# Stick-breaking attention of a decoder layer: values summed by parts, with a multiply-add scan

**Trace summary.** How to read it: one execution, slowest core, us unless ns; L and a number is a source line. 1 busy time by engine, 2 the same in 40 slices (tenths; PEclk the granted TensorE clock), 3 DMA queues, 4 the chain that set the end, 5 groups by cost and what they waited for, 6 DMA issues and landing times.

```text
span 2003.4 us, 25305 instructions
## 1 busy us (share of the span) xinstructions
PE 1965.0 (98%) x9321; PEld 1618.8 (81%) x9321; DVE 1357.2 (68%) x1833; ACT 897.8 (45%) x1596; POOL 628.6 (31%) x460
## 2 busy tenths in 40 slices
PE   7999999999999999999999999999999999999998
PEld 6888888887887788766788888888888888878887
DVE  7765565559799755688555655568656556579897
ACT  6534434433445434688534344444443343434444
POOL 1354554530002344565221000220646455410001
PEclk9999999999999999999999999999999999999999
DMA  4223223235501113753334322141332222275102
GB/s 158 74 74 95 84 74 96 84 137 194 195 1 63 69 43 107 216 150 97 95 116 136 106 74 63 53 116 39 88 90 77 87 85 74 74 257 174 63 1 85
DMA packets 221251, 198.55 MB, mean 99 GB/s; under 512 B 7708, under 2 KB 172104, under 8 KB 221128
## 3 DMA queue, kind: packets, MB, share of 16 engines
q1 hardware_dynamic: 219952, 194.80, 31.4%
q10 hardware_dynamic: 1176, 2.12, 0.3%
HBM read 157.05 MB, written 39.85 MB: 98 GB/s over the span
## 4 chain that ended last, share of the span: by engine, by line
PE 60%; DVE 5%; ACT 2%; issue 1%; POOL 0%; ACTq 0%; DVEq 0%; POOLq 0%
PE ps L1135 18%; PE ps L1137 18%; PE ps L1136 18%; PE ps L1504 1%; PE ps L1485 1%; DVE wb_lo L2188 1%; DVE rest L2666 1%; PE ps L1471 1%; DVE sr_lo L2188 1%; ACT act_hi L1656 0%; ACT wb_hi L1656 0%; ACT beta L2069 0%; PE ps L1475 0%; PE ps L1622 0%; ACT rest L2053 0%
## 5 line engine op out<-in xcount | busy, mean ns | idle before, releaser
L2188 DVE TENSOR_TENSOR w_lo<-st,w_hi 128x512 fp32r<-128x512 f32 x160 | 175.0, 1095 | 177.8 <-ACT w_hi L1656 177.5
L1135 PE MATMUL ps<-T_hi,w_lo 128*128 128x512 f32 x640 | 249.5, 390 | 0.6 <-issue 0.4
L1137 PE MATMUL ps<-T_hi,w_hi 128*128 128x512 f32 x640 | 249.0, 389 | 0.0
L1136 PE MATMUL ps<-T_lo,w_hi 128*128 128x512 f32 x640 | 249.0, 389 | 0.0
L1135 PE MATMUL ps<-tr_hi,sr_lo 128*128 128x512 f32 x616 | 242.0, 393 | 3.9 <-DVE tr_lo L2188 3.2
L1136 PE MATMUL ps<-tr_lo,sr_hi 128*128 128x512 f32 x616 | 239.9, 389 | 0.0
L1137 PE MATMUL ps<-tr_hi,sr_hi 128*128 128x512 f32 x616 | 239.8, 389 | 0.0
L1135 PE MATMUL ps<-B_hi,w_lo 128*128 128x512 f32 x576 | 226.1, 393 | 3.6 <-DVE B_lo L2188 2.7
L1136 PE MATMUL ps<-B_lo,w_hi 128*128 128x512 f32 x576 | 225.1, 391 | 0.0
L1137 PE MATMUL ps<-B_hi,w_hi 128*128 128x512 f32 x576 | 225.0, 391 | 0.0
L1135 PE MATMUL ps<-act_hi,wb_lo 128*128 128x512 f32 x384 | 152.5, 397 | 2.0 <-DVE wb_lo L2188 1.9
(11 more groups left out here) (328 smaller groups left out, 4309.8 us busy)
## 6 DMA issues: line engine op xcount, KB each, us to landing
gate_raw<-in_ffn_w_gate SPq DMA_DIRECT2D x44, 512.0 KB, 5.3
up_raw<-in_ffn_w_up SPq DMA_DIRECT2D x44, 512.0 KB, 5.2
h_spill<-up_s SPq DMA_DIRECT2D x66, 256.0 KB, 2.0
piece_A<-in_ffn_w_down SPq DMA_DIRECT2D x32, 512.0 KB, 4.4
piece_B<-h_spill SPq DMA_DIRECT2D x32, 512.0 KB, 7.4
wb_raw<-in_w_out SPq DMA_DIRECT2D x16, 512.0 KB, 3.7
wb_raw<-in_mem_w_kv SPq DMA_DIRECT2D x16, 512.0 KB, 3.8
wb_raw<-in_mem_w_q SPq DMA_DIRECT2D x16, 512.0 KB, 3.7
```

The costliest lines, as they stand in the source:

```text
L1135: pe.matmul(to, w_lo, m_hi, start=first, stop=False, skip_group_check=joins)
L1136: pe.matmul(to, w_hi, m_lo, start=False, stop=False, skip_group_check=joins)
L1137: return pe.matmul(to, w_hi, m_hi, start=False, stop=last, skip_group_check=joins)
L2188: return dve.tensor_tensor(to, value, plain(hi), ALU.subtract)
```

**Starting point.**

| | before |
| --- | --- |
| device time, median of 3 | 2005.06 us |
| span of the profiled execution | 2003.4 us |
| PE busy, whole span | 1965.0 us (98%) |
| DVE busy, whole span | 1357.2 us (68%) |
| ACT busy, whole span | 897.8 us (45%) |
| POOL busy, whole span | 628.6 us (31%) |
| attention stage, 838 to 972 us: PE busy | 121.40 of 134.00 us |
| the same: DVE / ACT / POOL busy | 108.19 / 107.55 / 77.90 us |
| 855 to 870 us: DMA busy share, GB/s | 0.89, 252 |

**Task.**

```python
for i in range(S // Q_BLOCK):                     # blocks of 128 queries
    q0 = i * Q_BLOCK; kv_len = q0 + Q_BLOCK
    z = einsum("bhqd,bhkd->bhqk", q[:, :, q0:kv_len], k[:, :, :kv_len]) * Dh ** -0.5
    strict = k_pos[None, :] < q_pos[:, None]
    log_rest = where(strict, log_sigmoid(-z), 0.0)
    suffix = cumsum(log_rest, axis=3, reverse=True) - log_rest
    a = where(strict, exp(log_sigmoid(z) + suffix), 0.0)   # beta[s] * product of (1 - beta[j]), s < j < t
    out = einsum("bhqk,bhkd->bhqd", a, v[:, :, :kv_len])
```

**Modification.** With C[s] = the sum of a[j] for j >= s, the output, which is the sum of a[s] v[s], equals the sum of C[s] (v[s] - v[s-1]). C comes from one scan from the last key backwards, C[s] = rest[s] * C[s+1] + beta[s]. So the scan's second operand is now `beta`, the scan's result itself is transposed, and GpSimd's product for each tile is gone. The values are replaced by differences `v_diff`: two DMAs shift the values by one token into a new buffer (SBUF to SBUF, 127 partitions by 8 by 512 float32, and the one row that crosses over), and eight GpSimd subtractions of 128x512 make the differences. They stand in SyncE's list behind the loads of heads 2 and 3, and the values products wait for them. Both sigmoids of a tile are now issued back to back, ahead of the copies of `aT`. `rest` and `beta` have four buffers each (before: three and five), the transposes take turns in three PSUM banks (before: two), and the first half of x's residual is loaded by SyncE behind the differences, no longer by ScalarE at the stage's end. The first output tile now waits for the last `aT` copies. Renamed semaphores are left out here.

```diff
@@ -152,10 +152,10 @@
                      ("mem_sq", [P, D], F32)],
                     [("mq_hi", [P, DC, HALF], F32R), ("mq_lo", [P, DC, HALF], F32R)])
         r3 = laid(204,
-                    [("beta", [P, 4, SEQ], F32)],
+                    [("v_diff", [P, TC, HALF], F32)],
                     [("mk_hi", [P, DC, MEM], F32R), ("mk_lo", [P, DC, MEM], F32R)])
         r4 = laid(32,
-                    [("rest", [P, 3, SEQ], F32),
+                    [("beta", [P, 3, SEQ], F32),
                      ("aT", [P, AT_BLOCKS, 2 * P], F32)],
                     [("mv_hi", [P, MC, D], F32R), ("mv_lo", [P, MC, D], F32R),
                      ("prob", [P, 2, HT, MEM], F32),
@@ -205,6 +205,8 @@
         k_hi2 = [r1["k_hi2"], at(188, "k_hi2_1", [P, 2, SEQ], F32R)]
         k_lo2 = [r1["k_lo2"], at(196, "k_lo2_1", [P, 2, SEQ], F32R)]
         beta_last = at(102, "beta_last", [P, SEQ])
+        rest_early = at(180, "rest_early", [P, 2, SEQ])
+        rest_late = at(172, "rest_late", [P, 2, SEQ])
         sb("arena", [P, ARENA * 256])
         memT_hi, memT_lo, mem_rows, mem_tmp, mem_sq = (
             r2["memT_hi"], r2["memT_lo"], r2["mem_rows"], r2["mem_tmp"], r2["mem_sq"])
@@ -213,9 +215,10 @@
         PLACES = 2 * NG
         pool_hi = [a_hi_t[half][:, c, :] for half in range(2) for c in range(QC)]
         pool_lo = [a_lo_t[half][:, c, :] for half in range(2) for c in range(QC)]
-        rest, aT = r4["rest"], r4["aT"]
-        BETAS = 5
-        beta = [*(r3["beta"][:, n, :] for n in range(4)), beta_last[:]]
+        aT, v_diff = r4["aT"], r3["v_diff"]
+        BETAS = RESTS = 4
+        beta = [*(r4["beta"][:, n, :] for n in range(3)), beta_last[:]]
+        rest = [*(rest_early[:, n, :] for n in range(2)), *(rest_late[:, n, :] for n in range(2))]
         mv_hi, mv_lo, prob, pT_hi, pT_lo = r4["mv_hi"], r4["mv_lo"], r4["prob"], r4["pT_hi"], r4["pT_lo"]
         ident = sb("ident", [P, P])
         ones = sb("ones", [P, P])
@@ -690,13 +691,11 @@
             holds.update((b, m) for b in range(*z_bank[m]))
         assert all(end <= 4 for _, end in z_bank)

-        STILL_BANK = a_bank[A_PROJ + 4]
-        TURN_BANKS = [b for b in (4, 5, 6) if b != STILL_BANK]
-        assert STILL_BANK != 7
+        TURN_BANKS = (4, 5, 6)

         def turns(m):
             i = tile_at(m)[1]
-            return [(turns_before[m] + n, TURN_BANKS[(turns_before[m] + n) % 2], 4 * n, min(4 * n + 4, i + 1))
+            return [(turns_before[m] + n, TURN_BANKS[(turns_before[m] + n) % 3], 4 * n, min(4 * n + 4, i + 1))
                     for n in range(i // 4 + 1)]

         turn_of = [(m, first) for m in range(M) for _, _, first, _ in turns(m)]
@@ -912,8 +911,17 @@
                     q_store(i, k)
             stack_load(2)
             stack_load(3)
+            sp.wait_ge(a_free, A_PROJ)
+            sp.wait_ge(s_pads, 6)
+            sp.dma_start(v_diff[1:P, :, :], v_all[0:P - 1, :, :]).then_inc(s_shift, 16)
+            sp.dma_start(v_diff[0:1, 1:TC, :], v_all[P - 1:P, 0:TC - 1, :]).then_inc(s_shift, 16)
             sp.dma_start(xT[:, :, tok(1)], x_spill.rearrange("(c p) t -> p c t", p=P)[:, :, tok(1)]
                          ).then_inc(s_x_in[HT], 16)
+            sp.wait_ge(s_vdiff, TC)
+            for n in range(HT):
+                sp.dma_start(xT[:, 2 * n:2 * n + 2, tok(0)],
+                             x_spill.rearrange("(c p) t -> p c t", p=P)[:, 2 * n:2 * n + 2, tok(0)]
+                             ).then_inc(s_x_in[n], 16)
             for h in range(4, HEADS):
                 stack_load(h)
@@ -1102,6 +1110,8 @@
                 if i + 1 < NQ:
                     q_left_sum(i + 1, 3)

+            pool.wait_ge(p1_done, q_product(NQ - 1, 5))
+            pool.memset(v_diff[0:1, 0, :], 0.0).then_inc(s_pads, 1)
             for k in range(QC, PLACES):
                 g, half = divmod(k, 2)
                 pool.wait_ge(s_pl_hi, k + 1)
@@ -1109,12 +1119,10 @@
                 pool.tensor_tensor(pool_lo[k], u_all[:, g, PAD + half * HALF:PAD + (half + 1) * HALF],
                                    plain(pool_hi[k]), ALU.subtract).then_inc(s_pl, 1)

-            for m in range(M):
-                n = (tile_at(m)[1] + 1) * P
-                pool.wait_ge(s_sig, 2 * (m + 1))
-                pool.wait_ge(s_scan, m + 1)
-                pool.tensor_tensor(beta[m % BETAS][:, 0:n - 1], beta[m % BETAS][:, 0:n - 1], rest[:, m % 3, 1:n],
-                                   ALU.mult).then_inc(s_a, 1)
+            pool.wait_ge(s_shift, 32)
+            for j in range(TC):
+                pool.tensor_tensor(v_diff[:, j, :], v_all[:, j, :], v_diff[:, j, :],
+                                   ALU.subtract).then_inc(s_vdiff, 1)

             for q in range(4, 8):
                 for c in range(DC):
@@ -1477,31 +1485,32 @@

             def turn(m):

-                pe.wait_ge(s_a, m + 1)
+                pe.wait_ge(s_scan, m + 1)
                 for nth, bank, first, end in turns(m):
-                    if nth >= 2:
-                        pe.wait_ge(*turned(nth - 2))
+                    if nth >= 3:
+                        pe.wait_ge(*turned(nth - 3))
                     for j in range(first, end):
                         mm = pe.transpose(ps[:, bank, (j - first) * P:(j - first + 1) * P],
-                                          beta[m % BETAS][:, j * P:(j + 1) * P], ident[:])
+                                          rest[m % RESTS][:, j * P:(j + 1) * P], ident[:])
                     mm.then_inc(s_aT_ps, 1)

             def values(w, part):


                 hp, b = group_at(w)
+                n = 2 * b + 2
                 if part == 0:
+                    pe.wait_ge(s_vdiff, n)
                     pe.wait_ge(s_aT, copied(4 * w + 3, False))
                     if b >= 2:
                         pe.wait_ge(s_aT_dve, copied(4 * w + 3, True))
                     if w:
                         pe.wait_ge(s_o_free, w)
-                n = 2 * b + 2
                 for j in range(part * n // 2, (part + 1) * n // 2):
                     lo = P if j == n - 1 else 0
                     for g in range(2):
                         o = ps[64 * g:64 * (g + 1), 7, (w % 2) * 2 * P:(w % 2 + 1) * 2 * P]
-                        mm = pe.matmul(o[:, lo:], v_all[:, j, hp * P + 64 * g:hp * P + 64 * (g + 1)],
+                        mm = pe.matmul(o[:, lo:], v_diff[:, j, hp * P + 64 * g:hp * P + 64 * (g + 1)],
                                        aT[:, AT_FIRST[b] + g * n + j, lo:], start=j == 0, stop=j == n - 1)
                 if part:
                     mm.then_inc(s_o, 1)
@@ -1557,7 +1566,7 @@
             pe.wait_ge(q_lo, q_quarter(NQ - 1, "c11"))
             pe.wait_ge(p1_comb, q_comb(NQ - 2, "c12"))
             pe.wait_ge(s_pads, 5)
-            pe.wait_ge(s_ident_r, 1)
+            pe.wait_ge(s_const, 4 + PAD)
             for s in range(M + OUT_LAG):
                 if s < M:
                     scores(s)
@@ -1568,15 +1577,14 @@
                     pe.wait_ge(a_free, len(a_units))
                 if 0 <= s - TURN_LAG < M:
                     turn(s - TURN_LAG)
-                if s == M + 4:
-                    pe.wait_ge(s_scan, M)
+                if s == M + TURN_LAG:
+                    pe.wait_ge(s_aT, copied(M - 1, False))
+                    pe.wait_ge(s_aT_dve, copied(M - 1, True))
                     tile(B_STEPS[0])
                 if VALUE_LAG <= s < M + VALUE_LAG and (s - VALUE_LAG) % 4 < 2:
                     values(*divmod(s - VALUE_LAG, 4))


-            pe.wait_ge(s_aT, copied(M - 1, False))
-            pe.wait_ge(s_aT_dve, copied(M - 1, True))
             pe.wait_ge(s_o_free, W - 4)
             for step in B_STEPS:
                 k = b_first[step]
@@ -2048,9 +2056,15 @@
                     n = (tile_at(s)[1] + 1) * P
                     act.wait_ge(s_z, s + 1)
                     z = ps[:, slice(*z_bank[s]), :].rearrange("p b n -> p (b n)")[:, 0:n]
-                    if s >= 3:
-                        act.wait_ge(s_a, s - 2)
-                    act.activation(rest[:, s % 3, 0:n], z, ACT.Sigmoid, scale=-SB_SCALE).then_inc(s_sig, 1)
+                    if s < NG:
+                        act.wait_ge(s_pl, 2 * (s + 1))
+                    if s == 2:
+                        for slot in range(2):
+                            act.wait_ge(s_spill[slot], 64 * NQ)
+                    if s >= RESTS:
+                        act.wait_ge(s_aT_ps, turns_before[s - RESTS + 1])
+                    act.activation(rest[s % RESTS][:, 0:n], z, ACT.Sigmoid, scale=-SB_SCALE).then_inc(s_sig, 1)
+                    act.activation(beta[s % BETAS][:, 0:n], z, ACT.Sigmoid, scale=SB_SCALE).then_inc(s_sig, 1)
                 m = s - TURN_LAG
                 if 0 <= m < M:
                     for nth, bank, first, end in turns(m):
@@ -2061,12 +2075,6 @@
                             act.wait_ge(s_o, m // 4 - 1)
                         copy(aT_part(aT, m, first, end),
```

(34 more changed lines are left out.)

**Effect.** Slower: a run takes 5.1% more time than it did.

The changed kernel takes 2106.68 us (median of 4 runs, 2105.92 to 2108.19), the kernel before 2004.76 us in the same comparison. The ratio is 1.051, 95% interval 1.0495 to 1.0525: slower by about 102 us.

What follows compares the result with a forecast made beforehand. TensorE was taken to set the time, busy 121.4 of the stage's 134 us. The sum was 2005 + 16.5 (wait at the start) + 1 (end and lower clock) - 7 (gain) = 2015.5 us; predicted 2015 us, range 2006 to 2022.

Steps and rivals of the forecast that it cites:

- the price of that copy: Shifted copy in SyncE's queue behind the loads of heads 2 and 3: lands 15.2 us after issue, at about 867 us.
- The waiting itself: First values product: TensorE, running its list in order, stands still about 16 us for the differences; little is made up.
- The gain of 7 us: Attention stage: third transpose bank, earlier score bank release and shorter scan-to-transpose way return some 7 of TensorE's 12.6 us idle.
- The scan with multiply and add: VectorE's scan in the attention stage: should cost the same as with a multiply alone, 1345 ns on average.
- The term of about 1 us for the end and the lower clock: About 1 us more: first output tile waits for the last copies at the end, and lower clock after the idle stretch.

**Why the prediction was wrong.**

I had forecast 2015 us (2006 to 2022) with 0.82 for slower. The direction held, the size didn't: 2106.68 us against 2004.76 us. That it is so clearly slower is owed to a cost that I hadn't foreseen. With the copy at about the price that I had put on it, it would have been slower by 1.2% (2028.54 us), and that too lies outside the range, because the gain had the wrong sign.

**The main cause.** The shifted copy of the values writes partitions 1 to 127, and a DMA of 127 partitions went to a single one of the 16 DMA engines: 2 MB at 25 GB/s with the engines busy to 0.07. It was issued at 852.4 us and the first subtraction could start at 945.8 us. TensorE runs its list in order and stood 89.4 us before its first values product. With the same copy cut in pieces of 112 and 15 partitions the wait was 13.5 us and the kernel took 2028.54 us in place of 2106.68: that is 78 of the 102 us. With a 127-partition copy read from HBM in its place the wait was again 89.4 us. The rest of the 102 us is the copy in pieces (15.3 us, down to 2013.27 us without it) and the other parts of the change (7.4 us, down to 2005.84 us for the kernel before in that comparison, 1.1 us more than in the first). The Trainium skill, "DMA: Bandwidth & Descriptors", section "Why a DMA increments its semaphore by 16 and not by 1", says that a DMA is spread over the largest number of engines, up to 16, that divides the slowest dimension of both sides, and names 127 partitions as a case of one engine. The trace agrees, with its share of 0.07 and its 25 GB/s.

**The step that failed** is the price of that copy. I took it from the load of xT that stood in the same place of the same queue (2048 KB, 15.2 us to landing), because its bytes were nearly the same (the copy has 2032 KB) and the queue before it was full. The first subtraction could start only at 945.8 us, 93 us after the copy's issue. The count of partitions was the number that mattered: 128 for the load, 127 for the copy. The waiting itself was foreseen rightly: the first values product waits, TensorE stands still, little is made up. Once the copy is in pieces, the price taken from the load fits: about 17 us to landing, a stall of 13.5 us where I had said about 16. The copy stands behind the loads of the next heads there; whether it would land sooner in front of them wasn't tried.

**The gain of 7 us**, which a third bank for transposes, an earlier release of the score banks and a shorter way from scan to transpose were to give TensorE, is the second step that failed: it was wrong in sign. With the shift left out altogether (GpSimd then subtracts values that are already there, and the result is not the reference's), the rest of the change took 2013.27 us against 2005.84, 7.4 us slower. Two things hold it back:

- The start. The third buffer of `rest` lies where the last projected queries were, and its first sigmoid waited 3.0 us for their store to land (4.0 us in the changed kernel). Behind that sigmoid ScalarE makes `act_hi`, from which VectorE makes `act_lo`, and for this TensorE waited 4.5 us before its first transposes (before: 1.0 us). Its granted clock then was 0.83 on the mean from 838 to 858 us, where it had been 1.00. It came to its first values product at 858.19 us where it had been 853.03, 5.2 us later. That the whole of this comes from the wait for the store wasn't tried.
- The steady part. TensorE's waits for the copies of transposes, which the third bank was to take away, stayed: 10.4 us in the kernel without the shift from 860 to 980 us, 9.4 us in the kernel before from 860 to 972 us. A pair of heads (16 tiles) took 33.87 us against 32.66. In the kernel before, a `rest` buffer came free when GpSimd's product had read it; now the scan's result lies in it, so it is free only when TensorE has transposed it, and ScalarE, which needs it for the next sigmoids, waits for TensorE (25.7 us in that stretch). I had counted on the shorter way from scan to transpose and hadn't followed who frees the buffers. With `rest` freed at the scan and five buffers in place of four for the result, a pair took 32.44 us and the kernel 2008.22 us, against 2004.51 us for the kernel before in that comparison. The scan's start behind both sigmoids has a part as well: with a scan that starts behind one (and computes something else) a pair took 33.10 us.

Even with `rest` freed at the scan, the pair was only 0.2 us shorter than before the change, though 64 products had gone from GpSimd and a third bank had been added.

**What held, and what stays open.** The scan with multiply and add costs what the scan with a multiply alone did: 2292 ns at the longest against 2287 ns for 1024 keys, and 1368 ns against 1345 ns on the average of all 64 (for the changed kernel from its three groups of scans, 1351, 1550 and 1221 ns). The term of about 1 us for the end and the lower clock can't be judged as a whole, since no run isolates it. The end alone shows no cost: behind the two pairs of heads the kernel without the shift took 1071.5 us more, the kernel before 1072.4 us. The clock was 0.50 while TensorE stood, and 0.85 on the mean of the 11.7 us after; that, and two later dips of it (last section), are part of the 7.6 us by which the changed kernel was slower from the first values product on.

**What to carry to other kernels.**

Look at the partition count of a DMA before its bytes: a copy of 128 partitions shifted by one has 127, and cost 89.4 us of standing still here; the same copy as 112 and 15 partitions cost 13.5. Price a new DMA by a row with the same number of partitions, not only the same size. And when an operation is taken out of a chain of buffers, write down which engine frees each buffer afterwards, and how many buffers it has: a result kept in place binds the buffer to the next reader, and here that made a stage longer although GpSimd had been relieved of all its work in it.

**What the runs showed that I had not expected.**

The DMA behind the one of 127 partitions, 14 KB only, held SyncE's queue for 80.26 us at its issue, and all that stood behind it in the queue was issued after that (the load of xT at 933.65 us). With the 127 partitions read from HBM it was 80.64 us; in the kernel with the pieces the same issue took 0.81 us. So a slow DMA can block the issuing queue too, not only its own reader; what exactly it waited for wasn't tried.

TensorE's clock dipped in the middle of steady work, and not every time. Windows of the changed kernel late in the stage (granted clock: the last column but two):

```profile
1000.00:1005.00 5.00, 3.41 (x26) 2.32 (x25) 3.58 (x5) 3.96 (x11) 0.00 (x0) 1.00 0.94 215
1005.00:1010.00 5.00, 5.00 (x38) 4.00 (x39) 2.82 (x5) 2.98 (x9) 0.00 (x0) 1.00 1.03 229
...
1015.00:1020.00 5.00, 3.43 (x24) 2.62 (x22) 4.41 (x4) 4.13 (x8) 0.00 (x0) 1.00 0.00 0
1020.00:1025.00 5.00, 4.83 (x24) 3.57 (x25) 3.55 (x6) 2.74 (x6) 0.00 (x0) 0.66 0.00 0
1025.00:1030.00 5.00, 4.72 (x37) 3.84 (x37) 3.89 (x5) 4.23 (x10) 0.00 (x0) 1.00 0.00 0
```

After a stretch in which TensorE was busy 3.43 of 5 us the clock was at its lower level (1.2 of 2.4 GHz) for about two thirds of the next 5 us, 0.66 on the mean. After 3.41 of 5 us, 15 us earlier, it stayed at 1.00, and in the kernel with the pieces it did so after 3.27 of 5 us at about the same place of the pair (938 to 943 us there). What sets off a dip isn't shown. The two pairs, of the changed kernel and then of the one with the pieces:

```profile
963.81:999.25 35.44, 31.83 (x218) 23.64 (x217) 26.22 (x27) 25.71 (x54) 0.00 (x0) 0.95 0.39 90
999.25:1034.62 35.37, 31.76 (x218) 23.73 (x217) 26.30 (x27) 25.82 (x54) 0.00 (x0) 0.95 0.40 90
```

```profile
887.55:921.44 33.89, 30.28 (x218) 22.71 (x217) 26.15 (x27) 25.71 (x54) 0.00 (x0) 1.00 0.40 94
921.44:955.30 33.86, 30.26 (x218) 22.71 (x217) 26.19 (x27) 25.81 (x54) 0.00 (x0) 1.00 0.41 94
```

A pair with a dip took 35.4 us, one without 33.9 us, with the same instructions. I had first taken the whole 2.7 us over the 32.7 us of before for a cost of the new order; 1.5 of it was the clock.
